# Hybrid decoder block on eight cores: loading x a second time, feature by feature, in place of the mixer's transposes

## The chip, the cores and the metric

One Trainium2 chip, eight cores. Each core runs the same program on one sequence of the batch (4096 tokens, model width 1024); nothing is exchanged between cores. The metric is the device time in microseconds of the slowest core. Engines: TensorE (PE), VectorE (DVE), ScalarE (ACT), GpSimd (POOL) and SyncE (SP), which here only issues DMAs.

## The reference

For each sequence, with six modulation vectors computed once from c:

```python
h = rms_norm(x, norm1_pre) * (1.0 + scale1) + shift1
z = h @ w_in                                   # 1024 -> 512 (u) + 512 (v) + 512 (pool)
y_a = spatial_gating(z[..., :2 * D_A], ...)    # gelu(u) * (causal W over chunks of 128, of layer_norm(gelu(v)))
y_b = multiscale_pool(z[..., 2 * D_A:], ...)   # trailing means of 2, 4, 8, 16 minus the token, then w_pool
mix = jnp.concatenate([y_a, y_b], axis=-1) @ w_out
x = x + gate1 * rms_norm(mix, norm1_post)
h = rms_norm(x, norm2_pre) * (1.0 + scale2) + shift2
f = jnp.square(jax.nn.relu(h @ w_fc1)) @ w_fc2   # 1024 -> 4096 -> 1024
x = x + gate2 * rms_norm(f, norm2_post)
```

rms_norm divides each token by the root of the mean of its 1024 squares. What matters here is the first line: a factor for each token, then a scale and a shift for each feature.

## The kernel before, in words

The sequence is cut into 16 tiles of 256 tokens. Tiles 0 to 2 have their mixer in a prologue. Then come 16 rounds; round i runs the MLP of tile i, and woven into it is the mixer of tile i + 4 (in round 0 of tile 3 too) and the output projection of tile i + 3. A round has 16 steps, called jp in the code. In each step TensorE runs a block of 16 fc1 matmuls (128x256, line 676) and, from the third step on and for the hidden features of two steps before, a block of 8 fc2 matmuls (128x512, line 563); after step 15 two fc2 blocks follow, so three stand together. The function `stages` (line 241) sets by hand which pieces of mixer stand behind which step. All five engine programs walk through the same list, each engine running its part of a stage, and semaphores tie them together. An engine's queue is in order: an instruction that waits holds up all behind it.

The stages that the change touches, for the mixer tile t = i + 4 in a round i from 1 on:

- A1 (jp 4): ScalarE squares x with a sum for each token (line 719), VectorE makes the reciprocal root r1 (`dve_rstd`, lines 864 to 874).
- A2 (jp 5): ScalarE scales the first 128 tokens of x by r1 into the bf16 tile hbf (line 725), VectorE the other 128 (line 951).
- B (jp 7): TensorE transposes hbf in 16 pieces of 128x128 into two PSUM banks (line 455); ScalarE and VectorE each bring four of the eight feature blocks to the SBUF tile hP, with the scale and shift of the feature (lines 708 and 902).
- C (jp 8), D (jp 9), E (jp 10): the three input projections from hP (lines 473, 492, 502). The pooling adds P0 to P4 begin at jp 8 on VectorE, from line 914, and go on at GpSimd (line 366). F is the spatial matmul (line 519), G0 and G1 are the output projection (line 545) and its residual on VectorE (lines 1000, 1004).
- I1 (jp 6), I2 (jp 9), J (jp 11): the same as A1, A2, B for the second norm, of tile i + 1 (lines 772, 778, 1014, and again 455, 708, 902).

hP has two halves. Half i % 2 feeds the fc1 blocks of round i; the other takes the mixer's normalised tile at B and later, at J, that of the next round's MLP. In each jp ScalarE first does Relu (line 836) and Square (line 842) of the fc1 block, then its part of the stages. fc1 of step n waits for the Relu of step n - 2; fc2 of step n waits for its Square.

w_fc2 doesn't stay in SBUF. It streams as 16 slabs a round through four buffers: in round 0 and for six slabs of round 1 GpSimd loads them with a cast from f32 (line 349) and SP writes them back as bf16 (line 287); later SP reads the bf16 copy (line 293). At q = 2 SP stores a finished tile (line 298) and loads the x of tile i + 4 (line 273).

At a round's end VectorE evicts the MLP's result with the gate (line 1149) through tmp and vg, which F and the pooling also use.

Of the kernel before, what the change touches and what calls it, by code (L numbers as in the profile page):

```python
# [7 lines left out]
F32 = mybir.dt.float32  # L8
# [21 lines left out]
MB = (6, 7)  # L30
TB = (2, 3)
FB = (4, 5)
TR_ORDER = [(1, 0), (1, 1), (1, 2), (2, 0), (1, 3), (1, 4), (2, 1)] + [
    x for i in range(1, 15) for x in ((1, i + 4), (2, i + 1)) if x[1] < 16]


class Count:
# [29 lines left out]
    "d_psz", "d_sc", "d_wp", "d_fold", "d_row", "d_mc", "d_bt", "d_bb", "d_step", "d_r1", "d_r2", "d_h1", "d_h2", "d_t1", "d_t2",
# [6 lines left out]
def build(NT=16):  # L74
# [24 lines left out]
    with contextlib.ExitStack() as st:  # L99
# [141 lines left out]
        def stages(i):  # L241

            at = {jp: [] for jp in range(16)}
            if i == 0:
                for jp, st_ in ((0, "B"), (1, "C"), (1, "P0"), (2, "D"), (2, "P1"), (3, "E"), (3, "P2"), (4, "P3"),
                                (5, "F"), (5, "P4"), (6, "G0"), (7, "G1")):
                    at[jp].append((st_, 3))
            elif i + 3 < NT:
                at[0].append(("G0", i + 3))
                at[3].append(("G1", i + 3))  # L250
            if i + 4 < NT:
                b = 7
                for jp, st_ in ((2 if i == 0 else 4, "A1"), (3 if i == 0 else 5, "A2"), (b, "B"), (b + 1, "C"), (b + 1, "P0"), (b + 2, "D"), (b + 2, "P1"),
                                (b + 3, "E"), (b + 3, "P2")):
# [125 lines left out]
        def gpsimd_program(e):  # L380
# [331 lines left out]
        def act_stage(e, st_, t):  # L712
            slot = t % NX
            if st_ == "A1":
                e.wait_ge(S["l_x%d" % slot], 32 * (t // NX + 1))
                w(e, "d_r1", t)
                for s in range(2):
                    junk_free(e)
                    e.activation(out=junk[:], in_=xs(slot, s), func=AF.Square,
                                 accum_out=sm[:, c_ss1 + s:c_ss1 + s + 1]).then_inc(S["a_sq1"], 1)  # L720
                    junk_at("a_sq1", 2 * t + s + 1)
            elif st_ == "A2":
                e.wait_ge(S["d_r1"], t + 1)
                w(e, "p_tr", tr(1, t))
                e.activation(out=hbf[:, 0, :], in_=xs(slot, 0), func=AF.Identity, scale=r1[:, 0:1]).then_inc(S["a_h1"], 1)
            elif st_ == "B":
                act_norm_t(e, 1, t, G1, SH1, "a_t1")
            elif st_ == "C":
# [30 lines left out]
            elif st_ in ("G0", "G1"):  # L759
                s = int(st_[1])  # L760
                w(e, "d_rm", 2 * t + s - 1 if t > 0 else 0)
                e.wait_ge(S["p_o"], 4 * t + 2 * s + 2)
                junk_free(e)
                e.activation(out=junk[:], in_=banks2(gb(t, s)), func=AF.Square,  # L764
                             accum_out=sm[:, c_ssm + s:c_ssm + s + 1]).then_inc(S["a_sqm"], 1)
                junk_at("a_sqm", 2 * t + s + 1)
            elif st_ == "I1":
                w(e, "d_r2", t)
                e.wait_ge(S["d_res"], 2 * t + 2)
                for s in range(2):  # L770
# [171 lines left out]
        def dve_stage(e, step, st_, t):  # L942
            slot = t % NX
            if st_ == "A1":
                w(e, "a_h1", t)
                e.wait_ge(S["a_sq1"], 2 * t + 2)
                dve_rstd(e, step, sm[:, c_ss1:c_ss1 + 2], k_1, 1.0 / D, "d_r1")
            elif st_ == "A2":
                e.wait_ge(S["d_r1"], t + 1)
                w(e, "p_tr", tr(1, t))  # L950
                e.tensor_scalar(out=hbf[:, 1, :], in0=xs(slot, 1), scalar1=r1[:, 1:2], scalar2=None,
                                op0=ALU.mult).then_inc(S["d_h1"], 1)
            elif st_ == "B":
                dve_norm_t(e, 1, t, G1, SH1, "d_t1")
            elif st_ == "P0":
# [222 lines left out]
def _host_inputs(inputs, NT=16):  # L1178
# [31 lines left out]
    for b in range(x.shape[0]):  # L1210
# [23 lines left out]
```

## Time and profile before

| | us |
|---|---|
| median of 2 runs | 1427.81 (1347.73 and 1507.89) |
| the profiled execution | 1348.25 |
| its span, slowest core | 1346.7 |
| spans of the eight cores | 1341.0 to 1346.7 |
| TensorE busy | 1271.8 (94%) |
| ScalarE busy | 638.3 (47%) |
| VectorE busy | 486.0 (36%) |
| GpSimd busy | 123.0 (9%) |

The profile is of one execution, on its slowest core. The span runs from the first to the last instruction; the time of the execution is 1.55 us longer. Busy shares are means over the prologue and all rounds. TensorE's matmuls overlap, so the time that a block costs is read from the starts of its neighbours and not from durations.

### The profile page before, as it was taken

How to read it: one execution, taken by the hardware profiler on the slowest of the kernel's cores; microseconds unless marked ns; L12 is line 12 of the kernel's file. 1: busy time of each engine (PE TensorE's matmuls, PEld its weight loads, DVE VectorE, ACT ScalarE, POOL GpSimd, SP SyncE). 2: the span in 40 equal slices, each digit the busy share in tenths (PEclk: the TensorE clock that was granted, in tenths of full speed). 3: DMA queues.
4: the chain of work that ended last, by engine and by line, in shares of the span. 5: the costliest groups of instructions: out<-in, count | busy, mean ns of one | idle time of the engine just before them, and what ended most of it. 6: DMA issues, size and time to landing. Idle time of an engine off the chain costs nothing.

```text
span 1346.7 us, 26597 instructions; the slowest of 8 cores (1341.0 to 1346.7 us)
## 1 busy us (share of the span) xinstructions
PE 1271.8 (94%) x9026; PEld 841.6 (62%) x9026; DVE 486.0 (36%) x1382; ACT 638.3 (47%) x1129; POOL 123.0 (9%) x165
## 2 busy tenths in 40 slices
PE   4869697999999999999999999999999999999996
PEld 2445364657676666767676766667676766666663
DVE  1257625342425334343425334253424342212122
ACT  1242453445355555455454545455454644454442
POOL 1023012201101010100101010101001010000000
PEclk9889889999999999999999999999999999999998
DMA  9979889778533535353534435352524434455452
GB/s 260 272 249 283 160 166 180 149 215 200 177 121 126 172 111 178 99 181 98 183 110 138 160 110 188 101 183 97 186 98 148 147 126 157 151 179 179 155 179 99
DMA packets 54572, 217.85 MB, mean 162 GB/s; under 512 B 6180, under 2 KB 6308, under 8 KB 49832
## 3 DMA queue, kind: packets, MB, share of 16 engines
q1 hardware_dynamic: 49400, 190.95, 42.3%
q0 software_dynamic: 5040, 25.20, 11.8%
q8 instruction: 75, 1.23, 0.3%
q14 instruction: 57, 0.47, 0.1%
HBM read 216.16 MB, written 25.17 MB: 179 GB/s over the span
## 4 chain that ended last, share of the span: by engine, by line
PE 90%; DVE 4%; issue 2%; DMA 2%; ACT 1%; POOL 1%; DVEq 0%; ACTq 0%; POOLq 0%
PE ps L676 32%; PE ps L563 32%; PE ps L545 8%; PE ps L473 4%; PE ps L502 4%; PE ps L492 4%; PE ps L455 2%; PE ps L573 2%; DMA xb<-w_inT 1%; DMA fc2buf<-w_fc 1%; PE ps L584 1%; POOL tmp L366 0%; DVE tmp L1000 0%; PE ps L519 0%; PE ps L603 0%
## 5 line engine op out<-in xcount | busy, mean ns | idle before, releaser
L676 PE MATMUL ps<-hP,fc_sb 128*128 128x256 bf16 x4096 | 487.1, 273 | 0.0
L563 PE MATMUL ps<-fc2buf,hid 128*128 128x512 bf16 x2048 | 480.5, 380 | 3.7 <-DMA fc2buf<-w_fc 3.7
L676 PEld LDWEIGHTS ps<-hP,fc_sb 128*128 128x128 bf16 x4096 | 399.8, 98 | 83.1 <-issue 0.8
L563 PEld LDWEIGHTS ps<-fc2buf,hid 128*128 128x128 bf16 x2048 | 200.6, 98 | 198.9 <-issue 6.2
L836 ACT ACTIVATE junk<-ps 128x512 f32<-128x512 f32 x256 | 152.9, 597 | 250.8 <-PE ps L676 247.2
L842 ACT ACTIVATE hid<-junk 128x512 bf16<-128x512 f32 x256 | 161.3, 630 | 25.5 <-ACT junk L836 2.6
L366 POOL TENSOR_TENSOR tmp<-tmp 128x265 f32<-128x265 f32 (+1 forms) x78 | 54.6, 700 | 697.4 <-DVE tmp L914 691.8
L545 PE MATMUL ps<-w_out_sb,yT 128*128 128x512 bf16 x448 | 102.9, 384 | 4.5 <-DVE yT L928 4.5
L1149 DVE TENSOR_TENSOR tmp<-ps,gp 128x1024 f32<-128x1024 f32 x16 | 19.6, 1225 | 202.9 <-ACT junk L855 202.9
L708 ACT ACTIVATE hP<-ps,mc 128x256 bf16<-128x256 bf16 x128 | 61.9, 564 | 50.3 <-PE ps L455 37.5
L764 ACT ACTIVATE junk<-ps 128x1024 bf16<-128x1024 f32 x32 | 32.8, 1024 | 100.0 <-PE ps L545 99.9
L545 PEld LDWEIGHTS ps<-w_out_sb,yT 128*128 128x128 bf16 x448 | 44.2, 99 | 55.8 <-issue 7.2
L1000 DVE TENSOR_TENSOR tmp<-ps,gp 128x1024 f32<-128x1024 f32 x32 | 39.2, 1224 | 76.7 <-ACT junk L764 75.4
L473 PE MATMUL ps<-hP,w_p 128*128 128x256 bf16 x512 | 61.4, 280 | 3.4 <-ACT hP L708 2.9
L502 PE MATMUL ps<-w_v,hP 128*128 128x512 bf16 x256 | 60.1, 389 | 4.5 <-ACT fc2buf L740 4.5
L492 PE MATMUL ps<-hP,w_u 128*128 128x256 bf16 x512 | 60.2, 277 | 4.0 <-ACT hP L708 2.4
L969 DVE TENSOR_SCALAR sm<-sm 128x2 f32<-128x2 f32 x16 | 2.7, 168 | 162.0 <-ACT vg L751 162.0
L902 DVE TENSOR_SCALAR hP<-ps,mc 128x256 bf16<-128x256 bf16 x128 | 43.7, 404 | 45.6 <-PE ps L455 45.4
L473 PEld LDWEIGHTS ps<-hP,w_p 128*128 128x128 bf16 x512 | 51.2, 100 | 13.6 <-issue 3.9
L492 PEld LDWEIGHTS ps<-hP,w_u 128*128 128x128 bf16 x512 | 50.8, 100 | 13.9 <-issue 4.6
L855 ACT ACTIVATE junk<-ps 128x1024 bf16<-128x1024 f32 x32 | 32.8, 1025 | 55.5 <-PE ps L563 54.1
L914 DVE SCALAR_TENSOR_TENSOR tmp<-Z,mc 128x271 f32<-128x271 f32 x52 | 26.1, 501 | 66.3 <-ACT Z L732 61.8
(104 smaller groups left out, 874.3 us busy)
## 6 DMA issues: line engine op xcount, KB each, us to landing
fc2buf<-fc2s SPq DMA_DIRECT2D x234, 512.0 KB, 3.9
fc_sb<-wada SPq DMA_DIRECT2D x24, 1024.0 KB, 19.8
xb<-x SPq DMA_DIRECT2D x32, 512.0 KB, 5.9
out<-xb SPq DMA_DIRECT2D x32, 512.0 KB, 3.0
fc2buf<-w_fc POOLq DMA_DIRECT2D x22, 512.0 KB, 9.8
fc_sb<-w_fc POOLq DMA_DIRECT2D x8, 1024.0 KB, 22.1
fc2s<-fc2buf SPq DMA_DIRECT2D x16, 512.0 KB, 6.3
w_out_sb<-w_out POOLq DMA_DIRECT2D x1, 2048.0 KB, 19.3
```

The source lines that it names most:

```text
L366: e.tensor_tensor(out=b[:, lo:272], in0=a[:, lo:272], in1=a[:, lo - sh:272 - sh], op=ALU.add).then_inc(S["g_ad"], 1)
L473: ins = e.matmul(ps[:, MB[b], gg * T:(gg + 1) * T], lhsT=w_p[:, k, g * 128:(g + 1) * 128], rhs=hT[:, k, :], start=(k == 0), stop=(k == 7))
L492: ins = e.matmul(ps[:, MB[b], cc * T:(cc + 1) * T], lhsT=w_u[:, k, c * 128:(c + 1) * 128], rhs=hT[:, k, :], start=(k == 0), stop=(k == 7))
L502: ins = e.matmul(ps[:, MB[s], :], lhsT=hT[:, k, s * 128:(s + 1) * 128], rhs=w_v[:, k, :], start=(k == 0), stop=(k == 7))
L545: ins = e.matmul(ps[:, b0 + hf, :], lhsT=y[:, k, s * 128:(s + 1) * 128], rhs=w_out_sb[:, k, hf * 512:(hf + 1) * 512], start=(k == 0), stop ...
L563: ins = e.matmul(ps[:, 2 * s + hf, :], lhsT=hid[:, n % 3, jj * T + s * 128:jj * T + (s + 1) * 128], rhs=fc2buf[:, sl, jj, hf * 512:(hf + 1 ...
L676: ins = e.matmul(ps[:, FB[jp % 2], jj * T:(jj + 1) * T], lhsT=fc1_sb[:, jp // 4, k, (j % 8) * 128:(j % 8 + 1) * 128], rhs=h2T[:, k, :], st ...
L708: ins = e.activation(out=dst[:, k, :], in_=bank_bf(b)[:, k * 256:(k + 1) * 256], func=AF.Identity, scale=mc[:, gcol + k:gcol + k + 1], bia ...
L836: e.activation(out=junk_f, in_=ps[:, FB[jp % 2], :], func=AF.Relu).then_inc(S["a_relu"], 1)
L842: e.activation(out=hid[:, n % 3, :], in_=junk_f, func=AF.Square).then_inc(S["a_hid"], 1)
L902: ins = e.tensor_scalar(out=dst[:, k, :], in0=bank_bf(b)[:, (k - 4) * 256:(k - 3) * 256], scalar1=mc[:, gcol + k:gcol + k + 1], scalar2=mc ...
L1000: e.tensor_tensor(out=flat2(tmp), in0=banks2(gb(t, s)), in1=gp1[:], op=ALU.mult).then_inc(S["d_gm"], 1)
```

## The change

A second input, xt, holds x feature by feature: for each tile 128 partitions with 8 blocks of 256 tokens, f32. The host makes it by reordering x, without arithmetic. For the mixer tiles 5 to 15 (rounds 1 to 11):

- GpSimd loads xt of the tile with a cast straight into hP, at jp 1, once the fc1 blocks of the round before are done.
- A2: ScalarE does nothing. VectorE makes a 128x128 tile of ones and two diagonal matrices with r1 on the diagonal (f32, they lie in hbf).
- B stands at jp 6 rather than 7. TensorE multiplies ones by each diagonal (two f32 matmuls), which puts each token's factor on all 128 partitions in PSUM. VectorE multiplies hP by these factors, four feature blocks into tmp and four into vg; ScalarE and VectorE then apply scale and shift, four blocks each, back into hP.
- P0 waits until ScalarE has read tmp, and I2 waits for the factors' matmul.

Tiles 0 to 4 and stage J keep the transposes. In round 0, B of tile 4 stays at jp 7. `TR_ORDER`, which numbers the transposes for the semaphore, is shortened to match.

```diff
@@ stages
-                for jp, st_ in ((2 if i == 0 else 4, "A1"), (3 if i == 0 else 5, "A2"), (b, "B"), (b + 1, "C"), ...
+                for jp, st_ in ((2 if i == 0 else 4, "A1"), (3 if i == 0 else 5, "A2"), (b if i == 0 else b - 1, "B"), (b + 1, "C"), ...
@@ gpsimd_program
+                    if jp == 1 and XT <= i + 4 < NT:
+                        e.wait_ge(S["p_fc1"], 16 * i)
+                        e.dma_start(out=hP[:, hb(i + 4)].rearrange("p k t -> p (k t)"), in_=xt_d[i + 4]).then_inc(S["l_xt"], 16)
@@ pe_stage
+            if st_ == "B" and t >= XT:
+                e.wait_ge(S["d_dg"], 2 * (t - XT) + 2)
+                e.wait_ge(S["d_gm"], 2 * t)
+                for s in range(2):
+                    ins = e.matmul(ps[:, MB[0], s * 128:(s + 1) * 128], lhsT=ones_h, rhs=diag[:, s, :], start=True, stop=True)
+                ins.then_inc(S["p_r"], 1)
@@ act_stage
+            elif st_ == "A2" and t >= XT:
+                pass
...
+            elif st_ == "B" and t >= XT:
+                hT = hP[:, hb(t)]
+                e.wait_ge(S["d_xr"], 2 * (t - XT) + 1)
+                for k in range(4):
+                    ins = e.activation(out=hT[:, k, :], in_=flat2(tmp)[:, k * 256:(k + 1) * 256], func=AF.Identity,
+                                       scale=mc[:, G1 + k:G1 + k + 1], bias=mc[:, SH1 + k:SH1 + k + 1])
+                ins.then_inc(S["a_t1"], 1)
...
+                w(e, "p_r", min(t + 3, NT - 1) - XT + 1 if t > 1 else 0)
@@ dve_pool_first
+            w(e, "a_t1", t + 1 if g == 0 and t >= XT else 0)
@@ dve_stage
+            elif st_ == "A2" and t >= XT:
+                e.wait_ge(S["d_r1"], t + 1)
+                e.wait_ge(S["p_tr"], tr(2, t - 4) + 1)
+                e.tensor_scalar(out=ones_h, in0=ident[:], scalar1=0.0, scalar2=1.0, op0=ALU.mult,
+                                op1=ALU.add).then_inc(S["d_dg"], 1)
+                for s in range(2):
+                    ins = e.tensor_scalar(out=diag[:, s, :], in0=ident[:], scalar1=r1[:, s:s + 1], scalar2=None, op0=ALU.mult)
+                ins.then_inc(S["d_dg"], 1)
...
+            elif st_ == "B" and t >= XT:
+                hT = hP[:, hb(t)]
+                e.wait_ge(S["p_r"], t - XT + 1)
+                e.wait_ge(S["l_xt"], 16 * (t - XT + 1))
+                e.wait_ge(S["d_resf"], 2 * (t - 4))
+                e.wait_ge(S["g_ya"], t)
+                r = ps[:, MB[0]:MB[0] + 1, 0:256].to_broadcast([128, 4, 256])
+                for a, home in ((0, tmp), (4, vg)):
+                    e.tensor_tensor(out=flat2(home).rearrange("p (k t) -> p k t", k=4), in0=hT[:, a:a + 4, :], in1=r,
+                                    op=ALU.mult).then_inc(S["d_xr"], 1)
+                e.wait_ge(S["d_xr"], 2 * (t - XT) + 2)
+                for k in range(4, 8):
+                    ins = e.tensor_scalar(out=hT[:, k, :], in0=flat2(vg)[:, (k - 4) * 256:(k - 3) * 256],
+                                          scalar1=mc[:, G1 + k:G1 + k + 1], scalar2=mc[:, SH1 + k:SH1 + k + 1],
+                                          op0=ALU.mult, op1=ALU.add)
+                ins.then_inc(S["d_t1"], 1)
```

On TensorE, around B in a round from 1 on, this stands before (L676 is fc1, L563 is fc2, L473 is C; in brackets the semaphores waited for):

```order
L563 MATMUL ps<-fc2buf,hid 128x512 [waits a_hid,f2r0]
L563 MATMUL ps<-fc2buf,hid 128x512 x7
L676 MATMUL ps<-hP,fc_sb 128x256 [waits a_relu]
L676 MATMUL ps<-hP,fc_sb 128x256 x15
L563 MATMUL ps<-fc2buf,hid 128x512 [waits a_hid,f2r1]
L563 MATMUL ps<-fc2buf,hid 128x512 x7
L455 MATMUL ps<-ident_sb,hbf 128x128 [waits a_h1,d_h1,d_gm]
L455 MATMUL ps<-ident_sb,hbf 128x128 x15
L676 MATMUL ps<-hP,fc_sb 128x256 [waits a_relu]
L676 MATMUL ps<-hP,fc_sb 128x256 x15
```

and this after (the lines have new numbers: L688 is fc1, L575 fc2, L470 the matmuls of ones and diagonals):

```order
L575 MATMUL ps<-fc2buf,hid 128x512 [waits a_hid,f2r0]
L575 MATMUL ps<-fc2buf,hid 128x512 x7
L470 MATMUL ps<-hbf 128x128 [waits d_dg,d_gm]
L470 MATMUL ps<-hbf 128x128
L688 MATMUL ps<-hP,fc_sb 128x256 [waits a_relu]
L688 MATMUL ps<-hP,fc_sb 128x256 x15
L575 MATMUL ps<-fc2buf,hid 128x512 [waits a_hid,f2r1]
L575 MATMUL ps<-fc2buf,hid 128x512 x7
```

B has moved ahead by one fc1 and one fc2 block, sixteen matmuls have become two, and it waits for VectorE's diagonals alone, no longer for both halves of hbf.

On ScalarE, from A2 to B of the same round, before (L836 is Relu, L842 Square, L772 is I1, L708 is B):

```order
L725 ACTIVATE hbf<-xb,sm 128x1024 [waits d_r1,p_tr]
L836 ACTIVATE junk<-ps 128x512 [waits p_fc1,a_hid]
L842 ACTIVATE hid<-junk 128x512 [waits p_fc2,a_relu]
L772 ACTIVATE junk,sm<-xb 128x1024 [waits d_r2,d_res,a_hid]
L772 ACTIVATE junk,sm<-xb 128x1024 [waits a_sq2]
L836 ACTIVATE junk<-ps 128x512 [waits p_fc1,a_sq2]
L842 ACTIVATE hid<-junk 128x512 [waits p_fc2,a_relu]
L708 ACTIVATE hP<-ps,mc 128x256 [waits p_tr]
L708 ACTIVATE hP<-ps,mc 128x256 x3
```

and after (L858 is Relu, L864 Square, L744 is B, L793 is I1):

```order
L858 ACTIVATE junk<-ps 128x512 [waits p_fc1,a_hid]
L864 ACTIVATE hid<-junk 128x512 [waits p_fc2,a_relu]
L744 ACTIVATE hP<-tmp,mc 128x256 [waits d_xr]
L744 ACTIVATE hP<-tmp,mc 128x256 x3
L793 ACTIVATE junk,sm<-xb 128x1024 [waits d_r2,d_res,a_hid]
L793 ACTIVATE junk,sm<-xb 128x1024 [waits a_sq2]
L858 ACTIVATE junk<-ps 128x512 [waits p_fc1,a_sq2]
L864 ACTIVATE hid<-junk 128x512 [waits p_fc2,a_relu]
```

The scaling of hbf is gone, and B now stands ahead of I1 and of the next Relu and Square; it waits for VectorE (d_xr) where it waited for TensorE (p_tr).

On VectorE, the end of A1 and what follows, before (L951 is A2, L864 the first row of I1):

```order
L874 SCALAR_TENSOR_TENSOR sm<-sm 128x2 [waits d_step]
L951 TENSOR_SCALAR hbf<-xb,sm 128x1024 [waits d_r1,p_tr]
L864 TENSOR_SCALAR sm<-sm 128x2 [waits a_h2,a_sq2]
L866 TENSOR_SCALAR sm<-sm 128x2 [waits d_step]
L870 TENSOR_TENSOR sm<-sm 128x2 [waits d_step]
```

and after (L975 and L978 are A2, L993 and L997 B, L886 the first row of I1):

```order
L896 SCALAR_TENSOR_TENSOR sm<-sm 128x2 [waits d_step]
L975 TENSOR_SCALAR hbf<-ident_sb 128x128 [waits d_r1,p_tr]
L978 TENSOR_SCALAR hbf<-ident_sb,sm 128x128 x2
L993 TENSOR_TENSOR tmp<-hP,ps 128x1024 [waits p_r,l_xt,d_resf,g_ya]
L993 TENSOR_TENSOR vg<-hP,ps 128x1024
L997 TENSOR_SCALAR hP<-vg,mc 128x256 [waits d_xr]
L997 TENSOR_SCALAR hP<-vg,mc 128x256 x3
L886 TENSOR_SCALAR sm<-sm 128x2 [waits a_h2,a_sq2]
```

VectorE's part of B, behind I1 before, stands ahead of it, with two products of 1024 elements in it that were not there.

## Rows read from the trace of the kernel before

**Rows 1.** Page: TensorE's busy time; the granted clock in 40 slices.
```profile
PE 1271.8 (94%) x9026; PEld 841.6 (62%) x9026; DVE 486.0 (36%) x1382; ACT 638.3 (47%) x1129; POOL 123.0 (9%) x165
...
PEclk9889889999999999999999999999999999999998
```

**Rows 2.** What TensorE waited for from 245 us on: total, times, longest.
```profile
PE ps L563 <- DMA fc2buf<-w_fc: 3.7, 2, 2.8
PE ps L519 <- DVE hP L902: 0.3, 1, 0.3
```

**Rows 3.** The chain that ended last, two of its pieces: start, length.
```profile
345.67 5.18 PE ps L563 x24
...
420.82 5.18 PE ps L563 x24
```

**Rows 4.** Timeline of TensorE in round 7, jp 6 to 8: start, length.
```profile
752.49 1.89 PE L563 MATMUL ps<-fc2buf,hid 128*128 128x512 bf16 x8
754.21 1.91 PE L676 MATMUL ps<-hP,fc_sb 128*128 128x256 bf16 x16
...
757.69 1.06 PE L455 MATMUL ps<-ident_sb,hbf 128*128 128x128 bf16 x16
758.58 1.91 PE L676 MATMUL ps<-hP,fc_sb 128*128 128x256 bf16 x16
...
762.05 3.66 PE L473 MATMUL ps<-hP,w_p 128*128 128x256 bf16 x32
```

**Rows 5.** TensorE's f32 matmuls in the prologue: timeline, and one line's durations (min/median/max).
```profile
109.84 1.95 PE L603 MATMUL ps<-gp,fc2buf 128*128 128x256 f32 x8
111.62 3.66 PE L473 MATMUL ps<-hP,w_p 128*128 128x256 bf16 x32
...
122.69 0.51 PE L594 MATMUL ps<-sel,gp 128*128 128x4 f32 x4
123.05 3.61 PE L545 MATMUL ps<-w_out_sb,yT 128*128 128x512 bf16 x16
...
L603 PEld LDWEIGHTS ps<-gp,fc2buf x8: 190/190/192, 109.8 to 111.2; 128*128 128x128 f32 x8
```

**Rows 6.** Timeline of ScalarE, the same stretch of round 7.
```profile
752.31 1.15 ACT L725 ACTIVATE hbf<-xb,sm 128x1024 bf16<-128x1024 f32 x1 [1.24 <-DVE sm L874]
...
754.75 1.06 ACT L772 ACTIVATE junk<-xb 128x1024 bf16<-128x1024 f32 x1
...
757.23 0.60 ACT L836 ACTIVATE junk<-ps 128x512 f32<-128x512 f32 x1
...
758.84 1.93 ACT L708 ACTIVATE hP<-ps,mc 128x256 bf16<-128x256 bf16 x4 [0.29 <-PE ps L455]
```

**Rows 7.** Timeline of VectorE in round 7; last, one of its groups (busy, mean ns).
```profile
727.31 1.23 DVE L1149 TENSOR_TENSOR tmp<-ps,gp 128x1024 f32<-128x1024 f32 x1 [8.42 <-ACT junk L855]
728.45 0.14 DVE L883 TENSOR_SCALAR sm<-sm 128x1 f32<-128x1 f32 x1
...
752.33 0.75 DVE L951 TENSOR_SCALAR hbf<-xb,sm 128x1024 bf16<-128x1024 f32 x1 [0.18 <-DVE sm L874]
...
759.23 1.37 DVE L902 TENSOR_SCALAR hP<-ps,mc 128x256 bf16<-128x256 bf16 x4
...
L928 DVE SCALAR_TENSOR_TENSOR yT<-tmp,Z 128x256 bf16<-128x256 f32 x52 | 26.9, 517 | 38.4 <-POOL tmp L366 36.2 <-DVE tmp L914 2.3
```

**Rows 8.** Software DMA queue (packets, MB, share); TensorE and SP between rounds 0 and 1.
```profile
q0 software_dynamic: 5040, 25.20, 11.8%
...
262.88 1.91 PE L676 MATMUL ps<-hP,fc_sb 128*128 128x256 bf16 x16
...
272.12 3.46 PE L563 MATMUL ps<-fc2buf,hid 128*128 128x512 bf16 x8 [2.77 <-DMA fc2buf<-w_fc]
...
272.57 1.60 SPq L293 DMA_DIRECT2D fc2buf<-fc2s  x3
...
284.22 1.89 PE L563 MATMUL ps<-fc2buf,hid 128*128 128x512 bf16 x8
```

More of the change, by code:

```diff
@@ L19 @@
 NB = 4
+XT = 5
 LATE = range(6, 12)
@@ L32 @@
 FB = (4, 5)
-TR_ORDER = [(1, 0), (1, 1), (1, 2), (2, 0), (1, 3), (1, 4), (2, 1)] + [
-    x for i in range(1, 15) for x in ((1, i + 4), (2, i + 1)) if x[1] < 16]
+TR_ORDER = [(1, 0), (1, 1), (1, 2), (2, 0), (1, 3), (1, 4)] + [(2, i) for i in range(1, 16)]
 class Count:
@@ L57 @@
     "l_wa0", "l_wa1", "l_wa2", "l_wa3", "l_wa4", "l_wa5", "l_wa6", "l_wa7",
-    "l_x0", "l_x1", "l_x2", "l_x3", "l_x4", "st_a0", "st_a1", "st_a2", "st_a3", "st_a4",
+    "l_xt", "l_x0", "l_x1", "l_x2", "l_x3", "l_x4", "st_a0", "st_a1", "st_a2", "st_a3", "st_a4",
     "st_b0", "st_b1", "st_b2", "st_b3", "st_b4",
     "f2p0", "f2p1", "f2p2", "f2p3", "f2w0", "f2w1", "f2w2", "f2w3", "f2r0", "f2r1", "f2r2", "f2r3",
-    "p_ada", "p_col", "p_bc", "p_bt", "p_fold", "p_tr", "p_z", "p_u", "p_v", "p_sp", "p_o", "p_fc1", "p_fc2", "p_f0",
+    "p_ada", "p_col", "p_bc", "p_bt", "p_fold", "p_tr", "p_r", "p_z", "p_u", "p_v", "p_sp", "p_o", "p_fc1", "p_fc2", "p_f0",
     "a_th", "a_wsp", "a_fold", "a_gp", "a_sq1", "a_sq2", "a_h1", "a_h2", "a_t1", "a_t2", "a_z", "a_u", "a_vg", "a_vq",
     "a_sqm", "a_relu", "a_sqf", "a_hid",
-    "d_psz", "d_sc", "d_wp", "d_fold", "d_row", "d_mc", "d_bt", "d_bb", "d_step", "d_r1", "d_r2", "d_h1", "d_h2", "d_t1", "d_t2",
+    "d_psz", "d_sc", "d_wp", "d_fold", "d_row", "d_mc", "d_bt", "d_bb", "d_step", "d_r1", "d_r2", "d_h1", "d_h2", "d_dg", "d_xr", "d_t1", "d_t2",
     "d_zc", "d_s2", "d_pf", "d_rv", "d_vn", "d_ev", "d_gm", "d_rm", "d_res", "d_gf", "d_rf", "d_resf",
@@ L81, in build @@
     x_d = dt_in("x", [S_, D])
+    xt_d = dt_in("xt", [NT, 128, 2048])
     cvec_d = dt_in("cvec", [128, NCV])
@@ L164, in build @@
         junk_f = junk[:].bitcast(F32)
+        diag = hbf[:, 0, 0:512].bitcast(F32).rearrange("p (s n) -> p s n", s=2)
+        ones_h = hbf[:, 0, 512:768].bitcast(F32)
         rows_sb = fc2buf[:, 0, :, :].rearrange("p j n -> p (j n)").bitcast(F32).rearrange("p (r n) -> p r n", r=4)
@@ L252, in stages @@
                 b = 7
-                for jp, st_ in ((2 if i == 0 else 4, "A1"), (3 if i == 0 else 5, "A2"), (b, "B"), (b + 1, "C"), (b + 1, "P0"), (b + 2, "D"), (b + 2, "P1"),
+                for jp, st_ in ((2 if i == 0 else 4, "A1"), (3 if i == 0 else 5, "A2"), (b if i == 0 else b - 1, "B"), (b + 1, "C"), (b + 1, "P0"), (b + 2, "D"), (b + 2, "P1"),
                                 (b + 3, "E"), (b + 3, "P2")):
@@ L459, in pe_stage @@
         def pe_stage(e, st_, t):
-            if st_ == "B":
+            if st_ == "B" and t >= XT:
[4 more added lines that the diff above has]
+                ins.then_inc(S["p_r"], 1)
+            elif st_ == "B":
                 pe_transposes(e, 1, t)
@@ L944, in dve_stage @@
             if st_ == "A1":
-                w(e, "a_h1", t)
+                w(e, "a_h1", min(t, XT))
+                w(e, "d_dg", 2 * (t - XT))
                 e.wait_ge(S["a_sq1"], 2 * t + 2)
                 dve_rstd(e, step, sm[:, c_ss1:c_ss1 + 2], k_1, 1.0 / D, "d_r1")
+            elif st_ == "A2" and t >= XT:
[6 more added lines that the diff above has]
+                ins.then_inc(S["d_dg"], 1)
             elif st_ == "A2":
@@ L1223, in _host_inputs @@
         m["x"] = np.ascontiguousarray(x[b, :S])
+        m["xt"] = np.ascontiguousarray(x[b, :S].reshape(NT, T, 8, 128).transpose(0, 3, 2, 1).reshape(NT, 128, 2048))
         m["cvec"] = cvec
```

## The prediction

> **What bounds the kernel now.** I read the busy shares and the slices first. TensorE is busy 94% of the span, and its granted clock is 9 tenths or more from the eighth slice on [rows 1]. A share can hide pauses, so the second view was the list of TensorE's waits from 245 us on, which is nearly all of the sixteen rounds: 3.7 us for two slabs of w_fc2 and 0.3 us for VectorE, nothing else [rows 2]. The third was the chain that ended last: its three fc2 blocks at a round's end return after 75.15 us [rows 3], so a round that carries a mixer tile has one fixed length and TensorE sets it. The fourth was TensorE's own timeline in such a round. There each block starts where the one before it ended; starts, not durations, give the price, since durations overlap. The sixteen transposes start at 757.69 and the next fc1 block at 758.58: 0.89 us [rows 4]. Whatever leaves this queue is gained in full, whatever enters it is paid in full, and the other engines matter only where they become late.
>
> **The sum for TensorE.** The change removes one set of transposes from each of tiles 5 to 15, eleven sets. 11 x 0.89 = 9.8 us go. It adds for each two f32 matmuls, 128x128 by 128x128, which the trace of before does not have. Rows near them: the gate's f32 matmuls have 256 columns; four of them stand in the trace as eight rows, started at 109.84 with the next block at 111.62, so 1.78 us for four, 0.445 each, 0.222 for a row [rows 5]. With half the columns the streaming halves: 0.111 a row, and two matmuls are four rows, 0.45 us. The lower end is four f32 rows with hardly a column to stream: 122.69 to 123.05, 0.36 us [rows 5]. The upper end is four rows at the 256-column price, 0.89 us: no fewer columns can cost more. Between 0.36 and 0.89 I take 0.45, because the 256-column row is nearest in kind. The gain is then 0.89 - 0.45 = 0.44 us a tile, 11 x 0.44 = 4.9 us; the ends are 5.8 us and 0.
>
> **The rule that speaks against it.** A weight load of an f32 operand has a span of 190 ns in the gate's matmuls [rows 5]. They start every 0.222 us, with 256 columns to cover each load; the new ones have 128. The Trainium skill, "TensorE: Matmul & The Clock Gate", section "Weight-path perf modes — Fast Weight Load (FWL) and DoubleRow", says that the fast load is on only for 128 weights of a type other than FP32. Its section on LDWEIGHTS prices a plain load at columns/1.2 ns, 107 ns for 128. By that, and if no load hid behind a stream, two matmuls would take 4 x (107 + 107) ns = 0.86 us, an estimate from that page, and the change would gain 0.3 us in all instead of 4.9. No row of before has f32 loads over 128 columns, so this stays a rival.
>
> **Does B wait?** TensorE's new stage B stands one jp earlier. In rows 4 it starts where the fc1 block starts now, at 754.21, no longer at 757.69. It waits for VectorE's three small operations at A2. These begin where the 0.75 us scaling of hbf begins, at 752.33 [rows 7]. Their shape (128x128, one source) is not in the trace's rows; between 0.14 us and the 0.52 us of a 128x256 operation with two f32 sources [rows 7] (three: 0.4 to 1.6) I take 0.25 us each, as ident is bf16 and half as wide. They end at 753.1, so 1.1 us remain (1.5 to 0.3). Before, hbf was ready at 753.5 with 4.2 us to spare. ScalarE's half of the scaling, 1.15 us at 752.31, goes [rows 6].
>
> **Does C wait?** The factors land about 0.6 us after 754.21 (four starts of 0.11 us and a tail), at 754.8. VectorE then runs the two products, 128x1024, one operand in PSUM. The nearest row is the eviction with a gate, 1.23 us for a tensor_tensor of 1024 from PSUM [rows 7]: first at 756.1, second at 757.3. The same rate as the 256-wide operation (0.517 us for 256, so 2.07 us for 1024) is the other bound: 757.0 and 759.0. Of VectorE's four normalisations, 1.37 us now [rows 7], only the source moves, PSUM bf16 to SBUF f32: done at 757.3 + 0.1 + 1.4 = 758.8, and at 761.1 with 0.517 us each. ScalarE's four, 1.93 us [rows 6], start on the first product at 756.2 and end at 758.1. The C block starts after two fc1 and two fc2 blocks: 754.21 + 0.45 + (762.05 - 758.58) + (757.69 - 754.21) = 761.6 [rows 4]. Nobody is late: 2.8 us to spare, 0.5 by the bounds.
>
> **What ScalarE's queue holds up.** Its four normalisations now stand in jp 6 ahead of I1 and wait for VectorE there, so Relu and Square of jp 7 wait behind them. I1 takes 2.5 us (754.75 to 757.23) [rows 6]: 758.1 + 2.5 = 760.6, Square done by 761.9. Before, that Relu began at 757.23. TensorE needs this Relu for fc1 of jp 9 and the Square for fc2 of jp 9, both behind the C block, which ends at 761.6 + 3.5 = 765.1. So 3 us of cover remain. I1's reciprocal root on VectorE ends about 3.4 us later than now; I2, three jp on, uses it.
>
> **VectorE's sum.** It gains two products (2.5 us) and three small operations (0.75), and loses 0.75: +2.5 us in a 75 us round. ScalarE loses 1.15. Neither is on the path; both edits count zero while the two covers above stand.
>
> **The new transfer.** POOL issues it at a round's start, waits for fc1 of the round before, and behind it stand that round's casts (round 1 only) and the adds of jp 9 and on. 25.20 MB written by the software queue took 11.8% of 1346.7 us, so the 0.5 MB of a tile cost all sixteen engines 3.2 us [rows 8]. It has the end of one round and six jp of the next until B. The place to watch is its first issue: after fc1's last block of round 0, at 264.6, behind the slab that TensorE awaits until 272.12 and beside the three slab reads issued at 272.57. The first of these is needed at 284.22 [rows 8]. The reads have 11.6 us; even if all 3.2 us of the cast came first, 8.4 would be left. I count zero, with up to 3.2 us at risk once, for the case that the awaited slab itself is delayed.
>
> **The sum.** The profiled execution took 1348.25 us, with a span of 1346.7 us; 1348.25 - 4.9 = 1343.4. The median shown, 1427.81, is the middle of two runs 12% apart; the lower, 1347.73, agrees with the profiled one, so the forecast stands against that, a gain of 0.3 to 0.4%. About 2% is what a measurement of this kernel can tell from no change, and this is well inside it.
>
> **Rivals.**
> 1. The f32 loads do not hide. For: their span of 190 ns against 111 ns of streaming. Against: four of them with nothing to stream took only 0.36 us together. Price: 0.36 for loading plus 0.43 for streaming is 0.79 us, gain 0.10 us a tile, 1.1 us: 1347.2. The skill's figures, worked out above, would give 1348.0. Chance 0.15.
> 2. Slower: the factors are late. B has 1.1 us where it had 4.2, and every microsecond beyond is TensorE's, eleven times. It decides from the point where the diagonals end after 754.21. Were they 2.1 us later than I work out, a wait of 1 us a round would cost 11 and leave +6.1: 1354.4. For: the chain eviction of G1, reciprocal root, diagonals runs unbroken on VectorE up to there. Against: its length is set by rows that repeat every round. Chance 0.10.
> 3. The cast takes the DMA engines from the slabs in round 1. For: two of TensorE's waits are for slabs, just there. Against: the queue holds it behind the awaited slab. Price: its 3.2 us once: 1346.6. Chance 0.07. The Trainium skill, "DMA: Bandwidth & Descriptors", section "SWDGE vs HWDGE vs iDMA", says that an engine goes round its queues in turn. By that the cast would share with the reads and not with the awaited slab, which is in its own queue; no row of before shows such a pair apart.
>
> **How the numbers follow.** The likeliest case has 0.68: 1343.4, by its bounds 1342.5 to 1348.3. The spans of the eight cores in one execution differ by 5.7 us (1341.0 to 1346.7), and half of that below 1342.5 gives 1339.5 as the low end. Rivals 1 and 3 lie inside that. For rival 2 the range is opened to 1355. Range: 1339.5 to 1355. Faster by over 2% means below 1321, more than all transposes are worth: 0.02 for what I overlook. Slower by over 2% means above 1375, some 2.9 us of wait in each of eleven rounds: 0.05. Within 2%: 0.93.
>
> **What would show it.** Rounds 1 to 11 should last 75.15 - 0.44 = 74.7 us. The start of the two f32 matmuls to the next fc1 block should be 0.45 us (rival 1: 0.8). In the waits, TensorE should wait for no operation on hbf after 245 us (rival 2: eleven times), nor for ScalarE's or VectorE's hP. The waits for slabs should stay at 3.7 us (rival 3: up to 7). VectorE's products should last 1.2 us. A round of 75.15 us or more with no waits would make the sum wrong; so would a granted clock below 1 in the middle slices.

## The result and the profile after

| | before | changed |
|---|---|---|
| median | 1348.14 us (11 runs) | 1343.46 us (12 runs) |
| the profiled execution | 1348.25 us, span 1346.7 | 1342.29 us, span 1340.8 |

The ratio is 0.9965 with an interval of 0.9955 to 0.9976: 4.7 us less, clear of noise and far below 2%. A few executions of either kernel ran disturbed and are left out of the ratio; the 1427.81 us shown ahead was the middle of such a run and an undisturbed one.

The page of the changed kernel, the rows that answer to [rows 1] and to the software queue's row in [rows 8]:

```profile
PE 1267.0 (95%) x8894; PEld 838.1 (63%) x8894; DVE 511.4 (38%) x1426; ACT 627.8 (47%) x1118; POOL 129.3 (10%) x176
...
PEclk9889889999999999999999999999999999999998
...
q0 software_dynamic: 6624, 30.97, 15.0%
```

The shares hardly move: TensorE has 4.8 us less, VectorE 25 us more, ScalarE 10.5 us less, at the same clock. The time lies in the length of a round. The chain that ended last, its fc2 blocks at two rounds' ends (start, length), as in [rows 3]:

```profile
344.25 5.18 PE ps L575 x24
418.95 5.18 PE ps L575 x24
```

418.95 - 344.25 = 74.70 us, where it was 75.15. The ten rounds from 2 to 11 all have this length in the chain. Round 1 begins behind a wait for a slab and is counted from its first projection block to that of round 2:

```profile
276.31 3.62 PE L557 MATMUL ps<-w_out_sb,yT 128*128 128x512 bf16 x16
...
351.01 3.62 PE L557 MATMUL ps<-w_out_sb,yT 128*128 128x512 bf16 x16
```

74.70 us again, so eleven rounds gain 11 x 0.45 = 4.95 us. The medians are 4.7 us apart, and the two profiled executions 5.96. Of these, 4.95 are the rounds, and 0.96 were there when round 1's projection began (276.31 where it was 277.27), behind the waits for slabs. Those waits differ from one execution to the next and are not the change's gain: 3.7 us before, 2.6 in the changed kernel, 4.0 when the changed kernel was profiled again. Inside a round the timeline of TensorE (start, length), as in [rows 4]:

```profile
748.83 1.89 PE L575 MATMUL ps<-fc2buf,hid 128*128 128x512 bf16 x8
750.55 0.61 PE L470 MATMUL ps<-hbf 128*128 128x128 f32 x4
751.00 1.91 PE L688 MATMUL ps<-hP,fc_sb 128*128 128x256 bf16 x16
...
757.94 3.66 PE L485 MATMUL ps<-hP,w_p 128*128 128x256 bf16 x32
761.44 1.91 PE L688 MATMUL ps<-hP,fc_sb 128*128 128x256 bf16 x16
```

The two f32 matmuls (four rows) take 0.45 us from start to next start, where sixteen transposes took 0.89. What TensorE waited for from 245 us on, as in [rows 2]:

```profile
PE ps L575 <- DMA fc2buf<-w_fc: 2.6, 1, 2.6
PE ps L531 <- DVE hP L924: 0.3, 1, 0.3
```

No new wait stands there. The margins show on the other two engines. VectorE in the same round: the ones, the diagonals, the products, the normalisation, the first and the last row of I1's root.

```profile
748.31 0.23 DVE L975 TENSOR_SCALAR hbf<-ident_sb 128x128 f32<-128x128 bf16 x1 [0.18 <-DVE sm L896]
748.46 0.48 DVE L978 TENSOR_SCALAR hbf<-ident_sb,sm 128x128 f32<-128x128 bf16 x2
751.47 1.22 DVE L993 TENSOR_TENSOR tmp<-hP,ps 128x1024 f32<-128x1024 bf16 x1 [2.54 <-PE ps L470]
752.61 1.21 DVE L993 TENSOR_TENSOR vg<-hP,ps 128x1024 f32<-128x1024 bf16 x1
753.93 1.38 DVE L997 TENSOR_SCALAR hP<-vg,mc 128x256 bf16<-128x256 f32 x4
757.25 0.17 DVE L886 TENSOR_SCALAR sm<-sm 128x2 f32<-128x2 f32 x1 [1.93 <-ACT junk L793]
...
759.13 0.16 DVE L896 SCALAR_TENSOR_TENSOR sm<-sm 128x2 f32<-128x2 f32 x1
```

ScalarE: its part of B, and the Relu and Square of step 7 behind I1.

```profile
752.79 2.07 ACT L744 ACTIVATE hP<-tmp,mc 128x256 bf16<-128x256 f32 x4 [2.33 <-DVE tmp L993]
...
757.23 0.60 ACT L858 ACTIVATE junk<-ps 128x512 f32<-128x512 f32 x1
757.92 0.63 ACT L864 ACTIVATE hid<-junk 128x512 bf16<-128x512 f32 x1
```

The diagonals are ready at 748.94, 1.6 us before B starts at 750.55. The normalised tile is ready at 755.31, and C starts at 757.94: 2.6 us to spare. Relu and Square of step 7 are done at 758.55, while C holds TensorE until 761.44. These margins are much the same everywhere: in the eleven rounds of all eight cores the diagonals are ready 1.43 to 1.62 us before B, and the tile 2.27 to 2.63 us before C. An idle stretch in brackets, such as VectorE's 2.54 us before the products, costs nothing, since nobody waits for its end.

### The profile page after: what moved, and what is told of

Its sections match the earlier page's. It is cut to its first block, busy times and chain, and to the rows that moved or that the text cites. A ratio compares the mean times of both kernels' runs of the same rounds, so it can differ in the third digit from the quotient of the medians.

```text
span 1340.8 us, 26434 instructions; the slowest of 8 cores (1337.5 to 1340.8 us)
## 1 busy us (share of the span) xinstructions
PE 1267.0 (95%) x8894; PEld 838.1 (63%) x8894; DVE 511.4 (38%) x1426; ACT 627.8 (47%) x1118; POOL 129.3 (10%) x176
## 3 DMA queue, kind: packets, MB, share of 16 engines
q8 instruction: 74, 1.21, 0.4%
## 4 chain that ended last, share of the span: by engine, by line
PE 90%; DVE 4%; issue 2%; DMA 2%; ACT 1%; POOL 1%; DVEq 0%; ACTq 0%; POOLq 0%
PE ps L688 32%; PE ps L575 32%; PE ps L557 8%; PE ps L485 4%; PE ps L514 4%; PE ps L504 4%; PE ps L585 2%; PE ps L461 1%; DMA xb<-w_inT 1%; DMA fc2buf<-w_fc 1%; PE ps L596 1%; POOL tmp L369 0%; DVE tmp L1048 0%; PE ps L531 0%; PE ps L615 0%
## 5 line engine op out<-in xcount | busy, mean ns | idle before, releaser
L688 PE MATMUL ps<-hP,fc_sb 128*128 128x256 bf16 x4096 | 488.3, 273 | 0.0
L575 PE MATMUL ps<-fc2buf,hid 128*128 128x512 bf16 x2048 | 479.4, 379 | 2.7 <-DMA fc2buf<-w_fc 2.6
L688 PEld LDWEIGHTS ps<-hP,fc_sb 128*128 128x128 bf16 x4096 | 400.9, 98 | 83.8 <-issue 0.8
L575 PEld LDWEIGHTS ps<-fc2buf,hid 128*128 128x128 bf16 x2048 | 200.3, 98 | 196.9 <-issue 3.6
L858 ACT ACTIVATE junk<-ps 128x512 f32<-128x512 f32 x256 | 152.9, 597 | 274.5 <-PE ps L688 269.5
L864 ACT ACTIVATE hid<-junk 128x512 bf16<-128x512 f32 x256 | 161.2, 630 | 23.7 <-ACT junk L858 0.4
L785 ACT ACTIVATE junk<-ps 128x1024 bf16<-128x1024 f32 x32 | 32.8, 1024 | 100.0 <-PE ps L557 99.9
L720 ACT ACTIVATE hP<-ps,mc 128x256 bf16<-128x256 bf16 x84 | 40.5, 562 | 44.0 <-PE ps L461 31.1
L514 PEld LDWEIGHTS ps<-w_v,hP 128*128 128x128 bf16 x256 | 25.7, 101 | 36.8 <-issue 9.3
L924 DVE TENSOR_SCALAR hP<-ps,mc 128x256 bf16<-128x256 bf16 x84 | 28.6, 404 | 46.0 <-PE ps L461 45.9
## 6 DMA issues: line engine op xcount, KB each, us to landing
fc2buf<-w_fc POOLq DMA_DIRECT2D x22, 512.0 KB, 10.5
```

Of the source, the lines that this page charges most:

```text
L514: ins = e.matmul(ps[:, MB[s], :], lhsT=hT[:, k, s * 128:(s + 1) * 128], rhs=w_v[:, k, :], start=(k == 0), stop=(k == 7))
L575: ins = e.matmul(ps[:, 2 * s + hf, :], lhsT=hid[:, n % 3, jj * T + s * 128:jj * T + (s + 1) * 128], rhs=fc2buf[:, sl, jj, hf * 512:(hf + 1 ...
L688: ins = e.matmul(ps[:, FB[jp % 2], jj * T:(jj + 1) * T], lhsT=fc1_sb[:, jp // 4, k, (j % 8) * 128:(j % 8 + 1) * 128], rhs=h2T[:, k, :], st ...
L720: ins = e.activation(out=dst[:, k, :], in_=bank_bf(b)[:, k * 256:(k + 1) * 256], func=AF.Identity, scale=mc[:, gcol + k:gcol + k + 1], bia ...
L858: e.activation(out=junk_f, in_=ps[:, FB[jp % 2], :], func=AF.Relu).then_inc(S["a_relu"], 1)
L864: e.activation(out=hid[:, n % 3, :], in_=junk_f, func=AF.Square).then_inc(S["a_hid"], 1)
```

## The experiments

Theory A: TensorE's queue is the bound, the change gains the difference between 0.89 us of transposes and 0.45 us of f32 matmuls, and everything else is hidden. The rivals: f32 loads that don't hide, factors that are late, a transfer that costs, and, now that the gain is known, that it comes from elsewhere than the queue. Eleven runs in three groups, each group on one chip with its own runs of before. Ratios are against these.

In the first group the kernel before took 1367.8 us, so 20 us more than in the others, and its four kernels are as much longer. A lower granted clock of TensorE through rounds 0 and 1 goes with it: 0.79 in place of 0.93 between 160 and 290 us, and 0.82 in place of 1.00 between 290 and 345 us. The first two rows are the pair_twice kernel's, the next two those of the kernel before, whose trace is from another chip (columns: stretch, length, busy time of PE, PEld, DVE, ACT, POOL, clock, DMA share, GB/s):

```profile
160.00:290.00 130.00, 119.29 (x728) 73.99 (x726) 46.01 (x125) 49.83 (x91) 23.65 (x35) 0.79 0.80 156
290.00:345.00 55.00, 55.00 (x329) 35.77 (x328) 19.74 (x53) 24.49 (x41) 3.83 (x7) 0.82 0.75 187
```

```profile
160.00:290.00 130.00, 112.98 (x797) 74.02 (x796) 52.78 (x139) 54.38 (x98) 23.06 (x34) 0.93 0.84 172
290.00:345.00 55.00, 55.00 (x411) 38.28 (x409) 18.47 (x60) 30.03 (x54) 8.26 (x13) 1.00 0.77 189
```

From 345 us to 1100 us both have a clock of 1.00, so the lengths of rounds 2 to 11 compare directly, and the times compare within the group. Round 1 of this group is different: TensorE's blocks are longer there (an fc1 block 2.10 us and not 1.74), and VectorE's operations are not. In pair_twice the diagonals are ready 3.4 us before B in round 1 and 1.4 to 1.6 us in the others. A slower TensorE widens the cover.

### The price of the two matmuls: the pair twice

```diff
-                for s in range(2):
+                for s in (0, 1, 0, 1):
                     ins = e.matmul(ps[:, MB[0], s * 128:(s + 1) * 128], lhsT=ones_h, rhs=diag[:, s, :], start=True, stop=True)
```

> The changed kernel, with the two f32 matmuls of stage B done twice (the second pair writes the same values again). Theory A (TensorE's queue is the bound, and such a pair costs 0.45 us, loads hidden): rounds 1 to 11 last 74.70 + 0.45 = 75.15 us, 11 x 0.45 = 4.9 us more than the changed kernel, 1348.4 us. Rival 1 (f32 loads that don't hide; the first pair only profited from what stood before it): 0.79 us or more for the second pair, 1352.2 us. A theory in which the gain came from elsewhere than the queue (fewer waits, less for ScalarE) expects 1343.5 us again.

Measured: 1367.96 against 1367.8 us, ratio 1.000 (0.999 to 1.001). The second pair gives back all of the gain. The chain:

```profile
365.12 5.18 PE ps L575 x24
440.27 5.18 PE ps L575 x24
```

75.15 us a round, 0.45 more than 74.70. The second pair costs what the first did. Rival 1 falls: at 0.79 us a round would have had 75.49.

### The price of the transposes: sixteen more, in the kernel before

```diff
-            for k in range(8):
+            for k in [k for _ in range(2 if kind == 1 and t >= 5 else 1) for k in range(8)]:
```

> The kernel before, with the sixteen transposes of stage B done twice for tiles 5 to 15 (the second set writes the same values again). Theory A: 11 x 0.89 = 9.8 us more than before, 1357.9 us, rounds of 75.15 + 0.89 = 76.04 us. ScalarE and VectorE then start their normalisation 0.89 us later, which the 3.47 us up to C must cover: before, ScalarE was done 1.3 us ahead of C, so no wait. If the gain of the change had another source than the transposes' own time on TensorE, less than 9.8 us.

Measured: 1358.94 against 1349.04 us, 9.9 us more, ratio 1.0078 (1.0064 to 1.0092). The chain:

```profile
347.10 5.18 PE ps L563 x24
423.14 5.18 PE ps L563 x24
```

76.04 us a round, 0.89 more. With this, both terms of the sum are measured by adding them, not only by taking one away.

### The move alone

In the kernel before, B of tiles 5 to 15 goes behind step 6 and nothing else changes.

```diff
-                for jp, st_ in (..., (b, "B"), (b + 1, "C"), ...
+                for jp, st_ in (..., (b if i == 0 else b - 1, "B"), (b + 1, "C"), ...
```

> The kernel before, with one part of the change alone: stage B of tiles 5 to 15, still sixteen transposes of hbf, stands behind step 6. hbf is ready at 753.5 where B would start at 754.2, so Theory A expects no wait and, as the same blocks stand in TensorE's queue, no change: 1.000 of before, rounds of 75.15 us. If the place of B were part of the gain: faster than before by some of the 4.7 us. If 0.7 us is too little for ScalarE's half of hbf: slower, with waits for hbf.

Measured: 1348.05 against 1348.55 us, ratio 0.9996 (0.9959 to 1.0033). That interval is wide enough to hold the whole gain, so the round decides. The chain of core 3:

```profile
343.14 5.18 PE ps L563 x24
418.30 5.18 PE ps L563 x24
```

75.16 us a round, 75.15 in the mean of ten. The place of B gives nothing by itself. Beside it ran the changed kernel again.

> The changed kernel itself, beside the others on one chip: 0.9965 of before, rounds of 74.70 us.

Measured: 1343.36 us, ratio 0.9955 (0.992 to 0.999), the same gain within a wider interval.

### What the move is for: B back behind step 7

```diff
-                for jp, st_ in (..., (b if i == 0 else b - 1, "B"), (b + 1, "C"), ...
+                for jp, st_ in (..., (b, "B"), (b + 1, "C"), ...
```

> The changed kernel, with stage B of tiles 5 to 15 back behind step 7. In the changed kernel's trace the normalised tile is ready 4.76 us after B's start, and C then starts 0.45 us + one fc1 and one fc2 block (3.47 us) = 3.92 us after B. Theory A: TensorE waits at C for VectorE's last normalisation, about 0.85 us (0.9 with the semaphore) in each of eleven rounds: 9.4 to 10 us more, 1353 us; the gain of the change is gone and more. Rival (the place of B is free, since ScalarE and VectorE have time): 1343.5 us.

Measured: 1376.45 against 1367.8 us, ratio 1.0063 (1.0051 to 1.0076), 8.7 us slower than before and 8.5 us slower than pair_twice, which is 4.9 us above the changed kernel: 13.4 us more than the changed kernel, not 9.4 to 10. The direction holds, the size misses. TensorE's waits name the place, and its timeline shows B and C:

```profile
PE ps L485 <- DVE hP L997: 11.3, 10, 1.3
```

```profile
781.61 0.61 PE L470 MATMUL ps<-hbf 128*128 128x128 f32 x4
782.05 1.91 PE L688 MATMUL ps<-hP,fc_sb 128*128 128x256 bf16 x16
783.80 1.89 PE L575 MATMUL ps<-fc2buf,hid 128*128 128x512 bf16 x8
786.80 3.65 PE L485 MATMUL ps<-hP,w_p 128*128 128x256 bf16 x32 [1.11 <-DVE hP L997]
```

From B to C are 5.19 us, 1.27 more than the blocks between them need (0.45 + 3.47 = 3.92; the idle time in brackets is shorter since it begins at the end of the last matmul and not where the next could start). Rounds 2 to 11 last 76.0 us, 1.3 more than 74.70. The waits name C ten times and not eleven, since in round 1, at the lower clock, the blocks between B and C take 4.7 us and nearly cover the tile; C starts there 0.27 us later than it could:

```profile
326.01 2.27 PE L575 MATMUL ps<-fc2buf,hid 128*128 128x512 bf16 x8
328.38 4.36 PE L485 MATMUL ps<-hP,w_p 128*128 128x256 bf16 x32
```

Ten times 1.3 and once 0.3 make the 13.4 us. VectorE's timeline tells where the 0.4 us a round went that the expectation lacked:

```profile
782.51 0.16 DVE L896 SCALAR_TENSOR_TENSOR sm<-sm 128x2 f32<-128x2 f32 x1
782.82 1.22 DVE L993 TENSOR_TENSOR tmp<-hP,ps 128x1024 f32<-128x1024 bf16 x1 [0.15 <-issue]
...
785.28 1.38 DVE L997 TENSOR_SCALAR hP<-vg,mc 128x256 bf16<-128x256 f32 x4
```

Behind step 7, B stands after I1 on VectorE, and I1's root runs until 782.67. The products begin 1.21 us after B's start, not 0.92. I had taken the 4.76 us from B to the ready tile out of a place where VectorE was idle. That accounts for 0.3 us; the last 0.1 us lies between the ready tile (786.66) and the start of C (786.80), for which the expectation had 0.05.

### The cover at B: later factors

```diff
+                for _ in range(2):
+                    step.wait(e)
+                    step.up(e.tensor_tensor(out=flat2(tmp), in0=gp1[:], in1=gp1[:], op=ALU.mult))
+                step.wait(e)
                 e.tensor_scalar(out=ones_h, ...
```

> The changed kernel, with two tensor_tensor operations of 128x1024 f32 ahead of the ones and diagonals on VectorE; their result is overwritten unread. By the nearest row, 1.27 us, they take 2.5 to 2.9 us with their waits. In the changed kernel the diagonals are ready 1.6 us before B starts. Theory A: TensorE waits at B for what goes beyond that, 0.9 to 1.4 us in each of eleven rounds, 10 to 15 us more than the changed kernel, 1353 to 1359 us, and the waits name hbf eleven times. If a cover elsewhere (the PSUM banks, ScalarE) were what counts, 1343.5 us or much more than 1359 us.

Measured: 1377.93 against 1367.8 us, ratio 1.0074 (1.0059 to 1.0089), 14.8 us more than the changed kernel by the step over before. Its waits:

```profile
PE ps L470 <- DVE hbf L982: 12.6, 10, 1.5
```

and its chain:

```profile
364.74 5.18 PE ps L575 x24
440.88 5.18 PE ps L575 x24
```

76.14 us for this round, 1.44 more than 74.70; the ten rounds from 2 to 11 last 76.20 in the mean, 1.50 more, a little above the 0.9 to 1.4 expected. The total is inside the expected 10 to 15 us because there were ten waits and not eleven: in round 1, at the lower clock, the longer blocks of TensorE covered the added work. So rival 2 is a true mechanism: some 3 us of work ahead of B on VectorE use up the 1.6 us, and the rest is TensorE's. In the changed kernel it doesn't decide.

### The transfer: left out

```diff
-                    if jp == 1 and XT <= i + 4 < NT:
-                        e.wait_ge(S["p_fc1"], 16 * i)
-                        e.dma_start(out=hP[:, hb(i + 4)].rearrange("p k t -> p (k t)"), in_=xt_d[i + 4]).then_inc(S["l_xt"], 16)
...
-                e.wait_ge(S["l_xt"], 16 * (t - XT + 1))
```

> The changed kernel without the transfer of x feature by feature: its eleven DMAs and the wait for them are left out, so stage B normalises what lies in hP. Theory A (the transfer is hidden everywhere): 1343.5 us, and TensorE's wait for a slab at the end of round 0 stays near 2.6 us. Rival 3 (it takes the engines from the slabs in round 1, or slows x): up to 3 us less, 1340.5 us.

Measured: 1344.29 against 1349.04 us, ratio 0.997 (0.996 to 0.998), where the changed kernel had 0.9965. In the chain and in the waits:

```profile
348.11 5.18 PE ps L572 x24
422.81 5.18 PE ps L572 x24
```

```profile
PE ps L572 <- DMA fc2buf<-w_fc: 2.3, 1, 2.3
```

74.70 us a round, and 2.3 us for a slab at the end of round 0 where the changed kernel had 2.6 (4.0 in two waits when profiled again) and the kernel before 3.7 in two. The transfer costs nothing that these runs can tell. Rival 3 falls.

### Cheaper factors: bf16, and two bf16 parts

```diff
-        diag = hbf[:, 0, 0:512].bitcast(F32).rearrange("p (s n) -> p s n", s=2)
-        ones_h = hbf[:, 0, 512:768].bitcast(F32)
+        diag = hbf[:, 0, 0:256].rearrange("p (s n) -> p s n", s=2)
+        ones_h = hbf[:, 0, 512:640]
...
-                for s in range(2):
-                    ins = e.matmul(ps[:, MB[0], s * 128:(s + 1) * 128], lhsT=ones_h, rhs=diag[:, s, :], start=True, stop=True)
+                ins = e.matmul(ps[:, MB[0], 0:256], lhsT=ones_h, rhs=hbf[:, 0, 0:256], start=True, stop=True)
```

> The changed kernel, with ones and diagonals in bf16 (the factors are rounded to bf16) and one matmul of 256 columns in place of two f32 ones. Theory A: it costs a bf16 block of 256 columns, 0.11 us, where the pair cost 0.45: 11 x 0.34 = 3.7 us less than the changed kernel, 1339.7 us. If the switch between types or the wait for VectorE set the 0.45 us and not the four f32 rows: 1343.5 us.

Measured: 1359.29 against 1367.8 us, 8.5 us less, ratio 0.994 (0.9928 to 0.9952). The chain:

```profile
364.50 5.18 PE ps L574 x24
438.87 5.18 PE ps L574 x24
```

74.37 us a round, 0.33 less than the changed kernel, and the matmul takes 0.11 us to the next start:

```profile
769.13 0.27 PE L469 MATMUL ps<-hbf 128*128 128x256 bf16 x1
769.24 1.91 PE L687 MATMUL ps<-hP,fc_sb 128*128 128x256 bf16 x16
```

The other form is made to keep almost the precision of the f32 factors (by its arithmetic; no number on record gives the errors of the forms): the rounded diagonals and their remainders, added up in PSUM.

```diff
+                for h in range(2):
+                    ins = e.matmul(ps[:, MB[0], 0:256], lhsT=ones_h, rhs=hbf[:, 0, h * 256:(h + 1) * 256],
+                                   start=(h == 0), stop=(h == 1))
...
+                for s in range(2):
+                    ins = e.scalar_tensor_tensor(out=diag[:, 1, s, :], in0=ident[:], scalar=r1[:, s:s + 1],
+                                                 in1=diag[:, 0, s, :], op0=ALU.mult, op1=ALU.subtract)
```

> The changed kernel, with each factor as a sum of two bf16 parts: ones times the rounded diagonals, then ones times the remainders, accumulated, two bf16 matmuls of 256 columns each. VectorE has two small operations more ahead of B, about 0.5 us, of 1.6 us to spare. Theory A: 0.22 us in place of 0.45, 11 x 0.23 = 2.5 us less than the changed kernel, 1341.0 us. If the extra operations make B late: more than 1343.5 us, and the waits name hbf.

Measured: 1341.22 against 1349.04 us, ratio 0.9948 (0.9934 to 0.9962). TensorE's timeline in one round:

```profile
750.61 0.38 PE L470 MATMUL ps<-hbf 128*128 128x256 bf16 x2
750.83 1.91 PE L689 MATMUL ps<-hP,fc_sb 128*128 128x256 bf16 x16
```

0.22 us, as worked out, and no wait for hbf. Both ran once more beside the changed kernel.

> The kernel with bf16 ones and diagonals beside the changed kernel on one chip. Theory A: 3.7 us less than the changed kernel, 8.4 us less than before, 0.9938 of before, rounds of 74.37 us.

> The kernel with factors in two bf16 parts beside the changed kernel on one chip. Theory A: 2.5 us less than the changed kernel, 7.2 us less than before, 0.9947 of before, rounds of 74.48 us.

Measured, with before at 1348.55 us: the changed kernel 1343.36, the two-part form 1341.18 (ratio 0.9942, 0.9921 to 0.9962), bf16 factors 1339.73 (0.9944, 0.9907 to 0.9981). Both are faster than the kernel before. The intervals of the three overlap, so the times alone don't rank them; their rounds do, 74.70, 74.48 and 74.37 us, each the same in two profiled executions. The bf16 one rounds each token's factor, so the two-part form is the one to keep where that matters.

## Why the prediction was right

1343.4 us was forecast and 1343.46 is the median. The mechanism held; that the two agree to 0.1 us is luck, as single executions of the changed kernel on one chip scatter by about 2 us (1342.3 to 1344.2), and the wait for slabs alone differs by more than 1 us between two profiles of the changed kernel (2.6 and 4.0). Step by step:

- **TensorE is the bound, starts are prices.** Held. Four kernels that put something into its queue or took it out moved a round by the price of that block: +0.45 (pair twice), -0.33 (bf16) and -0.22 us (two parts) against the changed kernel, +0.89 us (transposes twice) against the kernel before. One reading was loose: the granted clock is not at 9 tenths or more in every slice from the eighth on, since the last slice has 8, in both kernels.
- **The transposes, 0.89 us.** Held, with 76.04 us a round when there were twice as many.
- **The f32 pair, 0.45 us between bounds of 0.36 and 0.89.** Held, by the trace and by the pair done twice. A weight load of these matmuls still has a span of 190 ns, as in [rows 5], though one starts every 0.11 us; it is hidden all the same. By the Trainium skill, "TensorE: Matmul & The Clock Gate", section "Weight-path perf modes — Fast Weight Load (FWL) and DoubleRow", the fast load is not on for FP32 weights. Its section "LDWEIGHTS (loading the stationary operand)" gives columns/1.2 ns for a load, from which 0.86 us is an estimate for the case that no load hides. The trace has 0.45 us, so the loads do hide; no run here tells whether they are fast or plain.
- **B does not wait.** Held, with 1.6 us to spare and not 1.1. The three small operations took 0.63 us, not 0.75. They also begin 2.24 us ahead of B (748.31 to 750.55), where 1.88 was read from round 7 of the kernel before (752.33 to 754.21); in that round the root that they wait for had a pause of 0.46 us:

```profile
752.00 0.16 DVE L874 SCALAR_TENSOR_TENSOR sm<-sm 128x2 f32<-128x2 f32 x1 [0.46 <-DVE sm L872]
```

- **C does not wait.** Held, with 2.6 us and not 2.8. One term was too small: the products begin 0.92 us after B and not 0.6. VectorE's part from there to the ready tile took 3.84 us (4.0 forecast). ScalarE's four normalisations took 2.07 us and not 1.93, with an f32 source in SBUF in place of a bf16 one in PSUM; no run parts the two differences.
- **ScalarE's queue.** Held: the Square of step 7 ends 8.0 us after B's start (7.7 forecast). I1's root on VectorE ends 8.7 us after B's start, 3.7 us later than before as counted from the same place (3.4 forecast). The expectation for B behind step 7 missed (13.4 us and not 9.4 to 10), as it left out what VectorE does at that place.
- **The engines' sums.** VectorE gained 25.4 us, 2.3 a tile (2.5 forecast); ScalarE lost 10.5, 0.95 a tile (1.15 forecast).
- **The transfer.** It costs nothing, as forecast, but its size was low: the queue's share went from 11.8% of 1346.7 us [rows 8] to 15.0% of 1340.8, 42 us more, 3.8 us a tile and not 3.2. The first one took 11.0 us to land and the others 7.4 at the median, and from its issue to the products are 33 us or more in each of the eleven rounds.
- **Rivals.** 1 and 3 fell by their own experiments. 2 did not occur, and the late factors showed its threshold to lie where the trace had it.

Left open: why the first group's chip granted a lower clock in rounds 0 and 1. There the cover at B grew to 3.4 us; what would make it shrink was not tried.

## What to carry to other kernels

When one engine's timeline has no gap in a repeating round, price an edit by the distance between starts on that engine and multiply by the rounds; then check each new wait against the slack at its place. A reordered copy of the input from HBM can replace transposes at no cost where the DMA engines have room (here they were busy 42% of the time from 345 to 1100 us before and 46% after), but the factor that must be spread over partitions then wants a home on TensorE, and its type sets what that costs of the 0.89 us gained: 0.45 us in f32, 0.22 in two bf16 parts, 0.11 in bf16. Slack is measured at the place where the instruction will stand, with that engine's queue as it is there, and at the clock of that stretch.

## What was not expected of the hardware

Four f32 weight loads, each with a span of 190 ns, came every 0.11 us beside 128 columns of streaming and added nothing. VectorE's product of a bf16 SBUF operand with a PSUM operand that is read four times over (1.22 us for 1024 elements) costs the same as one of two plain f32 operands (1.23 us in [rows 7]). And one chip ran all kernels 20 us longer; the traces taken on it have a granted clock of 0.79 to 0.82 from 160 to 345 us, and of 1.00 from there to 1100 us. In round 1, at that lower clock, the waits that VectorE put on TensorE in the other ten rounds nearly vanished.
